# The second mixer (mLSTM) of a two-layer trunk: straight program, new order of work on TensorE, sample tile with shared queries, states stored whole

**Profile.** How to read it: one execution, slowest core, us unless ns; L and a number is a source line. 1 busy time by engine, 2 the same in 40 slices (tenths; PEclk the granted TensorE clock), 3 DMA queues, 4 the chain that set the end, 5 groups by cost and what they waited for, 6 DMA issues and landing times. The chain is left out here.

```text
span 1995.3 us, 32221 instructions
## 1 busy us (share of the span) xinstructions
PE 1758.1 (88%) x13399; PEld 1542.2 (77%) x13399; DVE 817.9 (41%) x1436; ACT 516.7 (26%) x1114; POOL 315.1 (16%) x266
## 2 busy tenths in 40 slices
PE   5999969999945899999988867999999987999985
PEld 3899959898835777777766655999999985777763
DVE  4354543655552566666654325000010014345332
ACT  5344441432321223322320324211111102111101
POOL 5222211121011012111211012111111102000000
PEclk7999989999965799999999767999999995878877
DMA  6022212213154234433350134222312205423114
GB/s 174 8 88 88 88 57 53 100 36 100 68 158 132 60 73 101 99 97 77 79 148 25 33 72 146 88 77 65 109 45 66 67 23 185 116 79 105 57 44 48
DMA packets 248648, 166.27 MB, mean 83 GB/s; under 512 B 90995, under 2 KB 230492, under 8 KB 248521
## 3 DMA queue, kind: packets, MB, share of 16 engines
q1 hardware_dynamic: 248520, 164.44, 29.4%
HBM read 106.51 MB, written 57.89 MB: 82 GB/s over the span
## 5 line engine op out<-in xcount | busy, mean ns | idle before, releaser
L1855 PE MATMUL c_bank<-c_wo,c_ot 128*128 128x512 f32 (+1 forms) x288 | 127.8, 598 | 3.4 <-ACT c_ot L1360 3.4
L2472 DVE SCALAR_TENSOR_TENSOR e_t<-e_t,e_bank 128x512 f32<-128x512 f32 (+1 forms) x20 | 12.7, 633 | 288.1 <-ACT e_t L2425 288.1
L85 PE MATMUL e_bank<-e_wp0h,e_xh 128*128 128x256 f32 x432 | 122.6, 284 | 1.7 <-issue 1.7
L85 PE MATMUL e_bank<-e_wp1h,e_xh 128*128 128x256 f32 x432 | 122.4, 283 | 0.0
L86 PE MATMUL e_bank<-e_wp0l,e_xh 128*128 128x256 f32 x432 | 122.4, 283 | 0.0
L87 PE MATMUL e_bank<-e_wp0h,e_xl 128*128 128x256 f32 x432 | 122.4, 283 | 0.0
L86 PE MATMUL e_bank<-e_wp1l,e_xh 128*128 128x256 f32 x432 | 122.4, 283 | 0.0
L87 PE MATMUL e_bank<-e_wp1h,e_xl 128*128 128x256 f32 x432 | 122.3, 283 | 0.0
L1855 PEld LDWEIGHTS c_bank<-c_wo,c_ot 128*128 128x128 f32 (+1 forms) x288 | 52.0, 185 | 69.0 <-issue 64.3
L85 PEld LDWEIGHTS e_bank<-e_wp0h,e_xh 128*128 128x128 f32 x432 | 83.0, 192 | 2.0 <-issue 1.9
L87 PEld LDWEIGHTS e_bank<-e_wp0h,e_xl 128*128 128x128 f32 x432 | 83.0, 192 | 0.0
(11 more groups left out here) (567 smaller groups left out, 4733.6 us busy)
## 6 DMA issues: line engine op xcount, KB each, us to landing
k_w<-in_w_in_dram SPq DMA_DIRECT2D x33, 512.0 KB, 5.6
e_w<-in_w_in_dram SPq DMA_DIRECT2D x16, 1024.0 KB, 6.7
scratch_rw<-b_x SPq DMA_DIRECT2D x16, 544.0 KB, 2.7
scratch_qkv<-a_o SPq DMA_DIRECT2D x12, 544.0 KB, 5.4
e_xs<-scratch_xnT SPq DMA_DIRECT2D x8, 544.0 KB, 4.4
scratch_ql<-e_qb SPq DMA_DIRECT2D x8, 544.0 KB, 3.1
n_x<-in_x_prompt_dram SPq DMA_DIRECT2D x8, 512.0 KB, 7.6
c_ra<-scratch_rw SPq DMA_DIRECT2D x16, 256.0 KB, 3.5
```

The costliest lines, as they stand in the source:

```text
L85: pe.matmul(out, w[0], x[0], start=first, stop=False)
L1855: mm = pe.matmul(bank[c][0:T, :], OT[:, kt, 0:T], wo[:, kt, 512 * c:512 * c + 512], start=(kt == 0), stop=(kt == KT - 1))
L2472: dve.scalar_tensor_tensor(out=t2, in0=t2, scalar=1.0, in1=two(b, at), op0=ALU.add, op1=ALU.mult).then_inc(ev(f"free{b}"), 1)
```

**Timings so far.**

| what | value |
| --- | --- |
| time, three runs | 1997.36, 2012.92, 2013.0 us |
| profiled execution | 1996.97 us, span 1995.3 us |
| TensorE busy | 1758.1 us, 88% |
| VectorE busy | 817.9 us, 41% |
| ScalarE busy | 516.7 us, 26% |
| GpSimd busy | 315.1 us, 16% |
| first matmul of phase_mix1 | 1653.3 us |
| norm's GpSimd instruction in two neighbouring loop tiles | 1799.35 and 1830.10 us |
| TensorE busy in a stretch of 30.7 us, one loop tile | 29.03 us |
| VectorE busy in the same stretch | 13.02 us |

**Task.**

```python
def step(carry, blk):                        # mLSTM, by chunk, 8 heads, q/k 64 wide, v 128 wide
    inter = b_ + m[..., None]
    mt = jnp.maximum(inter, dmax_)
    pm = jnp.exp(d_ - mt[..., None]) * qk_
    e_inter = jnp.exp(inter - mt)
    num = e_inter[..., None] * (q_ @ cm) + pm @ v_
    den = e_inter * (q_ @ nm) + jnp.sum(pm, axis=-1)
    h = num / jnp.maximum(jnp.abs(den), jnp.exp(-mt))[..., None]
    cm = e_c[..., None, None] * cm + jnp.einsum('bhs,bhsk,bhsv->bhkv', w_s, k_, v_)
    nm = e_c[..., None] * nm + jnp.einsum('bhs,bhsk->bhk', w_s, k_)
    return (cm, nm, m_new), h
...
h = h * sigmoid(o_gate) * silu(z)
x = x + h @ w_out1
return rms_norm(x, norm_f_w), states
```

**Change tried.** All engines run tiles 0 to 7 and the sample tile as a straight program, so the copies of slices on ScalarE go. On TensorE the projection of tile i-1 is cut in two: the first 512 columns behind the spreading of the decays of tile i+1, the other 512 behind its keys and end decays, with tile i's turning after them. Banks are placed anew, and the residual row buffer XR is double. VectorE no longer waits for the norm's weights before its first instruction. The second half of the output weights is loaded after the queries of tile 1. In the sample tile each pair of heads shares one product of queries and batch columns, whose two halves are used as two row groups, with all four products made ahead, and its projection is four quarters with an update of a batch behind each. A state is stored by one transfer over 128 partitions and not two over 64, and the eight n states are turned on TensorE and stored by one transfer.

```diff
# SyncE
-                load_x(0, P)
-                sp.dma_start(nw[:, :], as_row(norm_w)).then_inc(ev("ld_nw"), 16)
-                load_wo(range(4))
-                during(0, P)
...
+                load_qk(0)
+                load_v(0)
+                load_g(0)
+                sp.wait_ge(ev("qk"), 1)
+                sp.wait_ge(ev("rows"), 1)
+                sp.wait_ge(ev("qe"), 1)
+                load_qk(1)
+                load_wo(range(4))
+                load_x(0)
+                sp.dma_start(nw[:, :], as_row(norm_w)).then_inc(ev("ld_nw"), 16)
+                for i in range(TILES):
+                    n, t = i + 1, i + 1
+                    sp.wait_ge(ev("num"), n)
+                    sp.wait_ge(ev("upd"), n)
+                    load_v(t)
+                    sp.wait_ge(ev("gate"), n)
+                    load_g(t)
+                    if t < TILES:
+                        sp.wait_ge(ev("qk"), n + 1)
+                        sp.wait_ge(ev("rows"), n + 1)
+                        sp.wait_ge(ev("qe"), n + 1)
+                        load_qk(t + 1)
+                    if i == 0:
+                        load_wo(range(4, KT))
+                    if i >= 2:
+                        keep_y(i - 2)
+                    if i >= 1:
+                        load_x(i)
...
-                    for h in range(2):
-                        r = slice(64 * h, 64 * h + 64)
-                        sp.dma_start(s_c[b].rearrange("(j h) k v -> h k j v", h=2)[h], Cb[r, b, :, 0:CV], allow_slow_non_contiguous=True).then_inc(ev("cb_out"), 16)
-                        sp.dma_start(s_n[b].rearrange("(j h) k -> h k j", h=2)[h], Cb[r, b, :, CV], allow_slow_non_contiguous=True).then_inc(ev("cb_out"), 16)
+                    sp.dma_start(s_c[b].rearrange("(j h) k v -> (h k) j v", h=2), Cb[:, b, :, 0:CV], allow_slow_non_contiguous=True).then_inc(ev("cb_out"), 16)
+                sp.wait_ge(ev("nt"), 1)
+                sp.dma_start(s_n.rearrange("b (j h) k -> (b j) (h k)", h=2), nt[:, :]).then_inc(ev("n_out"), 16)
# VectorE
-                            dve.scalar_tensor_tensor(out=Q1[k % 2][:, :, :], in0=bc(qe[:, h // 2, 0:T].rearrange("p (a t) -> p a t", a=1), [P, DB, SR]),
-                                                     scalar=K.head_cols[:, h % 2:h % 2 + 1], in1=K.batch_cols[:, :, :],
-                                                     op0=ALU.mult, op1=ALU.mult).then_inc(ev("q1"), 1)
+                    for j in range(NP):
+                        dve.tensor_tensor(Q1[j][:, :, :], bc(qe[:, j, 0:SR].rearrange("p (a t) -> p a t", a=1), [P, DB, SR]),
+                                          K.batch_cols[:, :, :], ALU.mult).then_inc(ev("q1"), 1)
...
-                dve.wait_ge(ev("ld_nw"), 16)
...
+                decays(0, P, K.lcausal)
+                queries(0, P)
+                masked(0, P)
+                keys(0, P)
+                for i in range(TILES):
+                    t = i + 1
+                    T = size(t)
+                    divide(i, P)
+                    decays(t, T, K.lcausal if T == P else K.lcausal_s)
+                    gate(i, P)
+                    if i >= 2:
+                        end_mean(i - 2, P)
+                    if i >= 1:
+                        end_add(i - 1, P, 0, 2)
+                    state(i)
+                    queries(t, T)
+                    masked(t, T)
+                    keys(t, T)
+                    if i >= 2:
+                        if i == 2:
+                            dve.wait_ge(ev("ld_nw"), 16)
+                        end_norm(i - 2, P)
+                    if i == 0:
+                        low_weights()
+                    turned(i, P, TURNED)
+                    if i >= 1:
+                        end_add(i - 1, P, 1, 1)
+                spread()
# TensorE
-                tile(0, P, None)
-                tile(1, P, 0)
-                with pe.Fori(2, TILES) as i:
-                    tile(i, P, i - 1)
-                end_rows(TILES - 1, P, TILES)
-                end_project(TILES - 1, P)
+                for i in range(TILES):
+                    n, t = i + 1, i + 1
+                    T = size(t)
+                    numerators(i, P)
+                    decays(t, T)
+                    if i >= 1:
+                        end_project(i - 1, P, 0, 2)
+                    scores(t, T)
+                    pe.wait_ge(ev("kw"), n)
+                    update(P, KW, (6, 7), "upd")
+                    rows(t, T)
+                    ends(t, T)
+                    if i >= 1:
+                        end_project(i - 1, P, 1, 1)
+                        pe.wait_ge(ev("x2_0"), i)
+                    pe.wait_ge(ev("kw"), n + 1)
+                    turn(i, P, TURNED)
+                pe.wait_ge(ev("x2"), TILES - 1)
+                for c in range(2):
+                    end_project(TILES - 1, P, c, 2 - c)
+                pe.wait_ge(ev("ld_c"), 32 * DB)
+                numerators(TILES, SR)
# TensorE, numerators of the sample tile
-                            for b in range(DB):
-                                mm = pe.matmul(o, Q1[k % 2][:, b, :], Cb[:, b, h // 2, :], start=False, stop=(b == DB - 1))
+                        for b in range(DB):
+                            for h in (2 * j, 2 * j + 1):
+                                r = half[h % 2]
+                                mm = pe.matmul(out[h], Q1[j][r, b, :], Cb[r, b, j, :], start=False,
+                                               stop=(b == DB - 1 and h >= 4), skip_group_check=True)
# TensorE, sample projection and updates
+                batch(0)
+                batch(1)
+                pe.wait_ge(ev("hr"), TILES + 1)
+                turn(TILES, SR, (3, 4))
+                batch(2)
+                batch(3)
+                for c in range(2):
+                    for half in range(2):
+                        project_half(TILES, SR, c, 6 + c, half)
+                        batch(4 + 2 * c + half)
```

More of the change, by code:

```diff
@@ L2535, in phase_mix1 @@
         GR = sb("gr", [P, D])
-        XR = sb("xr", [P, D])
+        XR = [sb(f"xr{b}", [P, D]) for b in range(2)]
         parts = lambda n, s: [ctx.enter_context(nc.sbuf_tensor(f"f_{n}{h}", s, F32R)) for h in "hl"]
@@ L2573, in split @@
             return slice(3 + b, 4 + b), t[:, :, 0:CV], t[:, :, CV]
[L2575 removed]
+        UPDATE = ((2, 5), (0, 1))
         def update_at(j, b3, b1, r=slice(0, P)):
@@ L2601, in load_wo, with keep_y @@
                         sp.dma_start(ws[:, kt % 4, :], w_out[kt * P:(kt + 1) * P, :]).then_inc(ev(f"ld_wo{kt % 4}"), 16)
[L2603 to L2619, removed]
+                def keep_y(f):
+                    sp.wait_ge(ev("y"), f + 1)
+                    sp.dma_start(y_p[0, f * P:f * P + P, :], yo[:, :]).then_inc(ev("stored"), 16)
@@ L2646, in _ @@
+                keep_y(TILES - 2)
+                load_x(TILES)
                 sp.wait_ge(ev("state"), TILES)
[L2647 to L2650, removed]
+                sp.dma_start(p_c[0].rearrange("(j h) k v -> (h k) j v", h=2), C[:, :, 0:CV], allow_slow_non_contiguous=True).then_inc(ev("c_out"), 16)
@@ L2675, in norm @@
                     pool.tensor_tensor(n1[0:T, 2:3], n1[0:T, 1:2], K.half_neg[0:T, 0:1], ALU.pow).then_inc(ev("n1r"), 1)
-                with pool.Fori(0, TILES) as f:
-                    norm(f, P)
-                norm(TILES, SR)
+                for f in range(TILES + 1):
+                    norm(f, size(f))
             @block.scalar
             def _(act):
[L2682 to L2701, removed]
-                    act.wait_ge(ev("rden"), i)
[L2703 to L2714, removed]
@@ L2715, in tile, with decays, sums @@
+                def decays(t, T):
+                    act.wait_ge(ev("dmin"), t + 1)
+                    act.activation(Dm[0:T, :, 0:T], Dm[0:T, :, 0:T], ACT.Exp).then_inc(ev("dexp"), 1)
+                def sums(i, T):
+                    act.wait_ge(ev("num"), i + 1)
+                    act.wait_ge(ev("rden"), i)
                     for b in (6, 7, 3, 4):
@@ L2718, in tile, with turned, end_square, pick @@
                     ins.then_inc(ev("den"), 1)
[L2719 to L2727, removed]
+                def turned(f, T, banks):
+                    act.wait_ge(ev("prj"), 2 * f)
+                    for b in range(2):
+                        act.wait_ge(ev("ot_mm"), 2 * f + b + 1)
+                        act.activation(OT[0][:, 4 * b:4 * b + 4, 0:T], v4(banks[b], P, T), ACT.Copy).then_inc(ev("ot_high"), 1)
+                def end_square(f, T):
+                    act.wait_ge(ev("x2"), f + 1)
+                    act.wait_ge(ev("stored"), 16 * f)
+                    act.activation(yo[0:T, :], XR[f % 2][0:T, :], ACT.Square, accum_out=n1[0:T, 0:1]).then_inc(ev("n1s"), 1)
+                decays(0, P)
+                for i in range(TILES):
+                    sums(i, P)
+                    if i >= 2:
+                        end_square(i - 2, P)
```

(165 more changed lines are left out.)

170 lines of the change are left out of this document (72 added, 98 removed).

**Outcome.** The kernel now needs 5.1% less time.

The changed kernel takes 1903.21 us (median of 4 runs, 1900.44 to 1908.26), the kernel before 2007.1 us beside it (1997.36 to 2013.0); the ratio is 0.9492, 95% interval 0.9462 to 0.9522. The forecast was 1953 us, within 1926 to 1979: the way was right, the gain larger: 103.9 us where 60 were forecast. The profiled runs have spans of 1995.3 and 1898.7 us, 96.6 apart; the profiled run of the kernel before is the shortest of its four.

What follows compares the result with a forecast made beforehand. The prediction took TensorE and its clock to bound the phase. Its terms, 44 + 4 - 6 + 6 + 5 + 10 = 63 us, less 3 for clock drops, gave 1953 us from 2012.92, 8 times in 10 between 1926 and 1979 us.

Steps and rivals of the forecast that it cites:

- 6.4 us a tile on gaps and clock: Prompt tiles: projection halves laid over other engines' work leave no wait, so a tile falls from 30.7 to about 24.3 us.
- its own terms, 5 and 1.67: Prompt tile: 10 us at half clock are worth about 5 us at full clock; the gaps give 1.67 us more.
- the matmuls of a prompt tile stay the same: Prompt tiles on TensorE: the matmuls are unchanged and only the projection moves; no saving was put on them.
- the work of a tile at full clock, 24.3 us: Prompt tile: its length on TensorE without gaps or half clock, about 24.3 us.
- 44 and 4, less 6: Some seven prompt tiles save 44 us, VectorE's dropped wait for norm weights 4; later output weights give back 6.
- The 3 us taken off for clock drops: Whole forecast: 3 us deducted from the summed saving of 63 us for clock drops that come back.
- 21 us: Sample tile and end: 6 us from half-height products, 5 from work lying ahead, 10 from state transfers and issue queue.
- 6 and 5 were forecast: Sample tile: 64 half-height products alternating between row groups save some 6 us; decays, keys and spread queries ahead save 5.
- 10 were forecast: Behind the sample products: 32 state transfers become nine and the issue queue behind the last update goes, saving 10 us.
- where 4 was forecast: Start of the phase: VectorE no longer sits 22.49 us for the norm's weights, put at 4 us saved.
- 6 was forecast: First projection: the second half of the output weights comes later and delays it, 6 us given back.
- The opposite case: Prompt tiles: scattered short waits hold half clock, 40 us a tile, about 2056 us; slower by over 1% given 0.03.

Runs made afterwards that it cites:

- a second kernel with the same prompt tiles: The changed kernel with the sample tile's 64 products of queries and states ordered one half after the other, against the changed kernel: 1897.89 us in one run.

**Why the prediction was right in direction and too small.**

The main cause of the measured gain, 2007.1 to 1903.21 us, is in the prompt tiles of the second mixer. TensorE bounds them before and after, and a tile fell from 30.75 us (29.1 us busy, clock 0.83) to 21.12 us (all of it busy, clock 1.00). Of the 96.6 us between the two profiled spans, 73.7 were won by the end of the last prompt tile's numerators. Two things did it. One is the order of the products in the numerators: all products of masked scores, with 128 rows of weights, now come before those of queries and state, with 64 rows. The other is the output projection of the tile before, laid in two halves into the places where TensorE waited. On the mean a tile became 9.3 us shorter (30.73 to 21.43), and each of the two gives about a third of that alone: with the new order of the products put alone into the kernel before a tile fell to 27.35 us, and with only this order undone in the changed kernel it took 27.3 us. The last third comes only when both are there: the mean clock is then 0.98, and 0.81 and 0.91 with one of them alone.

- **Right: TensorE and its clock are the bound, and the projection fills the gaps.** The prediction put 6.4 us a tile on gaps and clock (its own terms, 5 and 1.67, make 6.7). Between the kernel before with the new order of the products, 27.35 us a tile, and the changed kernel it is 6.2 us. With the projection put back into one block the kernel took 1965.62 us and a tile 28.88 us, with 3.9 us of gaps, more than the 1.67 us in the kernel before, and a mean clock of 0.81 over five tiles.
- **Wrong, and the step that failed: "the matmuls of a prompt tile stay the same".** Their number does, their cost does not. The prediction took the work of a tile at full clock, 24.3 us, from trace rows in which a product with 128 rows of weights and one with 64 rows alternate, and took their 6.58 us as fixed work. The change sorts them, and they take 2.98 us, 3.6 us less; this covers the 3.2 us between the forecast 24.3 and the measured 21.12. With the sorting alone undone the kernel took 1950.92 us, 48 more; with the sorting alone put into the kernel before it took 1984.81 us, where the kernel before took 2006.5. Of the 3.6 us a tile, 3.1 go to the changes of height, about 0.2 us each, and 0.54 to the two halves side by side: with only the latter given up the sixteen instructions of the 64-row products took 1.64 and not 1.10 us.
- **Missed with it: the clock falls behind the alternating products, without any gap.** The prediction tied the clock to gaps alone. With the sorting undone and no gap in the tile, the granted clock went to 0.50 for several microseconds behind these products in each of five tiles, and the tiles took 26.4 to 28.3 us where the longer products alone make 24.7. Of the 48 us that this costs, 29 are the longer products, by their price at full clock, and most of the rest is the clock.
- **Where the miss lies.** For the start and the prompt tiles the prediction took off 42 us (44 and 4, less 6), and the profiled spans show 73.7. Another 6 us lie in the kernel before, whose median of four runs is 2007.1 us and not 2012.92. The 3 us taken off for clock drops were about right: behind the start the clock fell twice in the changed kernel, each time for 3.4 us, which costs 1.7.
- **Right in size, but not term by term: the last part.** From the last prompt numerators to the end the prediction took off 21 us, measured were 22.6 (96.6 - 74.0). The sample tile's masked and state products together fell from 22.7 to 9.1 us, 13.6 and not 6; but another block of projection now lies behind the last prompt tile, so that 10.3 us were won up to the end of these products, where 6 and 5 were forecast. Behind them it was 12.3 us, where 10 were forecast. None of these parts was undone alone, except the order of the 64 state products: one half after the other they took 11.1 us and not 7.0.
- **The start: better than said.** VectorE's wait for the norm's weights went, and the numerators of tile 0 ended 11.4 us earlier: 4.6 from the earlier start, where 4 was forecast, and 6.8 because they also are sorted (4.82 us and not 11.60, at a mean clock of 0.61 and 0.50). The later weights cost the tile in which the first projection lies 7.6 us (28.70 and not 21.12), 5.0 of them waiting and the rest mostly half clock; 6 was forecast.
- **The opposite case, short waits that hold the clock at half, did not occur.** TensorE had no gap in five tiles, and one of them had a stretch at half clock, which made it 22.66 us.

With both parts undone and all else of the change kept the kernel took 2006.84 us, a ratio to the kernel before of 0.9992. That does not show that the rest of the change is worth nothing: a tile of that kernel takes 33.1 to 34.7 us and not 30.75, over seven tiles some 20 us more, an estimate from the two tile lengths, and about as much as start and sample tile save. Some 5 us are not settled either: alone the two parts cost 46.5 and 58.2 us, measured from the phase's first matmul to the end, and together 100.0.

**What to carry to other kernels.**

Read the pitch of short matmuls, the time from one start to the next, before taking them as fixed work: put products with the same number of weight rows next to each other, and let neighbours with 64 rows use different halves of the array. Then lay long work that is ready early (here the projection of the tile before) into the places where TensorE would wait for another engine, so that the tile has no gap and the clock stays. Where a kernel's runs spread by more than the effect, measure the phase from its own first instruction.

**What was not expected of the hardware.**

- Changing between 128-row and 64-row products costs about 0.2 us each time at full clock; 64-row instructions of 128x129 take 0.103 us in one half and 0.069 us in alternation, 128-row ones 0.117 us. The Trainium skill, "TensorE: Matmul & The Clock Gate", Part 3, says that products in different row groups run at the same time; the alternation agrees with it.
- The granted clock fell from 1.00 to 0.50 while TensorE was busy for 2.00 of 2 us, behind 6.58 us of alternating products followed by products 8 rows tall; it did so in each of five tiles. In the changed kernel, with sorted products, it did so in one of five tiles, in a second kernel with the same prompt tiles in two of five, and in four of five where the sorted 64-row products went one half after the other. What decides it is open.
- The time ahead of the phase varied by 26 us between profiled runs (first matmul of the phase at 1646.9 to 1673.0 us) though that code is the same in all. In the earliest run TensorE is busy for 1457.72 us ahead of it and in the latest for 1477.40 us, so 20 of the 26 us are the same instructions taking longer, at a mean granted clock of 0.92 and 0.91. Why the clock differs is open.
